# Key table with routing: routing products of two groups behind every second chunk, and the VectorE mixes ahead of the next one-hots

## The chip, the core and the metric

The kernel runs on one core of one Trainium2 chip. A core has a matrix engine (TensorE, PE in the rows, with its weight loads as PEld), VectorE (DVE), ScalarE (ACT), GpSimd (POOL) and SyncE (SP), which issues the loads. Each engine works through its own instruction list in order; they are tied to each other by semaphores alone. The metric is the device time of one execution in microseconds (us), the median of several runs.

## The reference

Two model layers on 256 tokens of width 1024. What the change touches is the last part of the second one, a feed-forward layer with 16,384 experts: a query picks for each of 8 heads the 16 best experts, and each token's result is a gated sum over the chosen ones.

```python
s = jnp.einsum('thpd,hpkd->thpk', q, sub_keys)          # two sets of 128 sub-keys
s_top, i_top = lax.top_k(s, 16)
cand = s_top[:, :, 0, :, None] + s_top[:, :, 1, None, :]
best, pos = lax.top_k(cand.reshape(tc, 8, 256), 16)
expert = ...                                            # i_top[0] * 128 + i_top[1] at pos
gate = jax.nn.softmax(best, axis=-1)
ue, ve = jnp.take(expert_u, expert, axis=0), jnp.take(expert_v, expert, axis=0)
h = jax.nn.gelu(jnp.einsum('thkd,td->thk', ue, xc), approximate=False)
return jnp.einsum('thk,thkd->td', gate * h, ve)
```

## The kernel before

The kernel gathers no expert. It computes H = Gelu(U x) for all 16,384 experts, as 128 chunks of 128 experts against 256 tokens; multiplies it elementwise by a routing matrix that holds the gates of the chosen experts and zero elsewhere; and multiplies the result by the table V in 128 more chunks. U is the key table of the title.

**Chunks.** Each chunk of weights (128 x 1024 fp32, 512 KB) goes through a ring of four buffers (`RING`): SyncE loads `raw`, ScalarE writes the high part `w_hi` (`split`, L538), and `w_lo = raw - w_hi` is made by VectorE (`split`, L1006) or, from chunk 64 of U on, by GpSimd (`lo_part`, L1693). TensorE's `reduce` (L1777 to L1779) does 24 matmuls for a chunk, three for each of 8 blocks: high by high, high by low, low by high. Its result lies in `bank[n % 4]`.

**Routing.** At chunk `TURN_AT` = 57 TensorE turns the chosen indices and gates, so that a column stands for a token. From chunk `DENSE_AT` = 60 on, the routing matrix is made for four tokens at a time: `GROUPS` = 64 groups g, one behind each of the chunks n = 60 + g. For a group:

- VectorE's `hots(g)` (L1570) compares an iota with the indices and writes the one-hots of both halves of the index, `hot[:, g % 2]`; it waits until product g - 2 is done, which read that buffer. `hots_low(g)` (L1577) writes the first one-hots times the low part of the gates, `hot_lo[:, g % 2]`.
- ScalarE's `gates_in(g)` (L919) multiplies the first one-hots by the gates, in four instructions, and signals `hots_gated`.
- TensorE's `dense(g)` (L2316, L2317), the routing product, does 8 matmuls of 128 x 128 in 16 bits into `bank[6 + g % 2]`; it waits for `hots_gated` of its group and for the mix of group g - 2, which read that bank.
- VectorE's `mix(g)` (L1588, L1591) takes the routing matrix of these four tokens to the 128 chunks: it multiplies those chunks of H that are stored already, and writes the bare routing value in place of the others. It waits for `dense(g)` and for the Gelu of chunk 59 + g.
- ScalarE's `h_step(n)` does the Gelu of chunk n: for tokens whose routing is there already in place in the bank (L911), for the others into the arena (L913). VectorE's `late(n)` (L1600) multiplies the first kind by the routing values that stand in the arena, and signals `h_late`; TensorE's chunk n + 4 waits for that before it writes the same bank.

**The order on each engine is the order of the code.** TensorE, for n from 60: chunk n, then `dense(n - 60)`. ScalarE: `split` of chunk n + 4 (which waits until chunk n has been used), `h_step(n)`, `gates_in(n - 60 + 2)`. VectorE: `hots(g + 2)`, `hots_low(g + 2)`, `mix(g)`, `late(n)`. GpSimd: `w_lo`, chunk for chunk. SyncE: loads, each waiting for the `w_lo` that frees its `raw`. Behind the 128 chunks of U the V table follows, 128 chunks of 12 matmuls of 128 x 512 (L2351).

Of the kernel before, what the change touches and what calls it, by code (L numbers as in the profile page):

```python
# [181 lines left out]
def build(nc, ins, out):  # L182
    with ExitStack() as ctx:  # L183
# [199 lines left out]
        DENSE_AT = 60  # L383
        GROUPS = TOK // 4
# [3 lines left out]
        def h_chunk(n, i=0):  # L388

            lo = n < TOP_FIRST  # L390
            part = arena[:, 0:SPLIT] if lo else arena[:, SPLIT:]
            part = part.rearrange("p (g e t) -> p e g t", g=TOK // 4, t=4)
            e = n if lo else n - TOP_FIRST
            return part[:, e] if isinstance(i, int) else part[:, bass.ds(4 * i + e, 1)].rearrange("p a g t -> p (a g) t")

        def h_group(b, i, lo):

            each = (TOP_FIRST if lo else NKEY - TOP_FIRST) * 4
            at = (0 if lo else SPLIT) + b * each
            flat = arena[:, at:at + each] if isinstance(i, int) else arena[:, bass.ds(i * 2 * each + at, each)]  # L400
            return flat.rearrange("p (e t) -> p e t", t=4)

        def by_four(ap):
            return ap.rearrange("p (g t) -> p g t", t=4)
# [590 lines left out]
        def _(dve):  # L995
# [569 lines left out]
            def hots(g):  # L1565

                if g >= 2:
                    dve.wait_ge(S("dense"), g - 1)
                e = bank[4][:, :].rearrange("p (c t s) -> p c t s", c=2, s=1)[:, :, 4 * g:4 * g + 4].broadcast_to([P, 2, 4, 128])
                dve.tensor_tensor(hot[:, g % 2], iota.rearrange("p (c k s) -> p c k s", c=1, k=1).broadcast_to([P, 2, 4, 128]), e, ALU.is_equal)\  # L1570
                   .then_inc(S("hots"), 1)

            def hots_low(g):

                dve.wait_ge(S("hots"), g + 1)
                low = bank[5][:, 4 * g:4 * g + 4].rearrange("p (k s) -> p k s", s=1).broadcast_to([P, 4, 128])
                dve.tensor_tensor(hot_lo[:, g % 2], hot[:, g % 2, 0], low, ALU.mult).then_inc(S("hots_lo"), 1)  # L1577

            def mix(g):

                dve.wait_ge(S("dense"), g + 1)
                dve.wait_ge(S("h_taken"), DENSE_AT + g)
                stored = DENSE_AT + g
                each = bank[6 + g % 2][:, :].rearrange("p (t e) -> p e t", t=4)
                for n0, n1 in ((0, TOP_FIRST), (TOP_FIRST, NKEY)):
                    kept_h, mid = h_group(g, 0, n0 == 0), min(max(stored, n0), n1)
                    if mid > n0:
                        m = dve.scalar_tensor_tensor(kept_h[:, 0:mid - n0], each[:, n0:mid], 1.0 / GATE_SCALE, kept_h[:, 0:mid - n0],  # L1588
                                                     ALU.mult, ALU.mult)
                    if mid < n1:  # L1590
                        m = dve.tensor_scalar(kept_h[:, mid - n0:], each[:, mid:n1], 1.0 / GATE_SCALE, None, ALU.mult)  # L1591
                m.then_inc(S("g_mixed"), 1)

            def late(n):

                built = min((n - DENSE_AT + 1) * 4, TOK)
                dve.wait_ge(S("h_taken"), n + 1)
                dve.wait_ge(S("g_mixed"), built // 4)
                dst = h_chunk(n)[:, 0:built // 4]
                dve.tensor_tensor(dst, by_four(bank[n % RING][:, TOK:TOK + built]), dst, ALU.mult).then_inc(S("h_late"), 1)  # L1600
# [7 lines left out]
                next_split += 1  # L1608
            for n in range(DENSE_AT, NKEY):
                g = n - DENSE_AT  # L1610
                if g + 2 < GROUPS:
                    hots(g + 2)
                    hots_low(g + 2)
                if g < GROUPS:
                    mix(g)
                if n == NKEY - 1:
                    dve.wait_ge(S("g_hi"), 1)
                    dve.tensor_tensor(by_four(f_lo[:, :]), h_chunk(0), by_four(f_hi[:, :].bitcast(F32)), ALU.subtract).then_inc(S("g_lo"), 1)
                late(n)
# [20 lines left out]
            for p in range(4):  # L1640
                n = NKEY - 4 + p
# [133 lines left out]
        def _(pe):  # L1775
# [10 lines left out]
            def reduce(b, o, i=0, per=RING, xh=x_hi, xl=x_lo):  # L1786

                s = b % RING
                pe.wait_ge(lo_ready, b + 1 + per * i)
                for k in range(KT):  # L1790
                    c = slice(k * P, k * P + P)
                    m = three(o, w_hi[:, s, c], w_lo[:, s, c], xh[:, k], xl[:, k], k == 0, k == KT - 1)
                m.then_inc(chunk_used, 1)
# [83 lines left out]
            def score(h):  # L1877
                f, p0, b = h // 2, 64 * (h % 2), h % 2
                pe.wait_ge(S("qk_rotated"), max(f, b) + 1)
                if h >= 2:  # L1880
                    pe.wait_ge(S("pT"), h - 1)
                r = slice(p0, p0 + 64)
                pe.matmul(bank[2 + b][:, 0:128], qkv[r, f, 0:128], qkv[r, 4 + f, 0:128], start=True, stop=True)
                pe.matmul(bank[2 + b][:, 128:384], qkv[r, f, 128:256], qkv[r, 4 + f, :], start=True, stop=True)\
                  .then_inc(S("qk_scored"), 1)
# [151 lines left out]
            def mix(n0, n1):  # L2037

                for n in range(n0, n1):
                    if n < 12:  # L2040
                        pe.wait_ge(S("shifted"), n - 1)
                    elif n < 16:
                        pe.wait_ge(S("mix_taken"), n - 1)
                    elif n < 20:
                        pe.wait_ge(S("conv_in"), n - 15)
                    else:
                        pe.wait_ge(S("shifted"), n - 9)
                    reduce(MIX + n, bank[n % 2][:, 0:TOK])
# [77 lines left out]
            for n, ((l, r), _) in enumerate(GRAM):  # L2126
                for b in range(4):
                    if n == 0 and b == 0:
                        pe.wait_ge(S("shifted"), 14)
                    if n == 0 and b == 1:  # L2130
                        pe.wait_ge(S("tok_major"), 6)
                    if n == 0 and b == 2:
                        pe.wait_ge(S("mixer_made"), BONUS_READ_AT)
                    if n == 0 and b == 3:
                        pe.wait_ge(S("tok_major"), 8)
                    for k in range(4):
                        for c, rc in enumerate(HALF):
                            m = pe.matmul(bank[2 * b + n][rc, k * 64:k * 64 + 64], fm(feat[l], b, k, c), fm(feat[r], b, k, c), start=True, stop=True)
                    m.then_inc(S("gram"), 1)
# [170 lines left out]
            def dense(g):  # L2310
                pe.wait_ge(S("hots_gated"), g + 1)
                if g >= 2:
                    pe.wait_ge(S("g_mixed"), g - 1)
                for k in range(4):
                    o = bank[6 + g % 2][:, k * P:k * P + P]
                    pe.matmul(o, hot[:, g % 2, 0, k], hot[:, g % 2, 1, k], start=True, stop=False)  # L2316
                    m = pe.matmul(o, hot_lo[:, g % 2, k], hot[:, g % 2, 1, k], start=False, stop=True)  # L2317
                m.then_inc(S("dense"), 1)

            for n in range(NKEY):  # L2320
                if n < 4:
                    pe.wait_ge(S("q_taken"), 13 + n)
                elif n - 4 < DENSE_AT:
                    pe.wait_ge(S("h_taken"), n - 3)
                else:
                    pe.wait_ge(S("h_late"), n - 3 - DENSE_AT)
                reduce(EXP_U + n, bank[n % RING][:, 0:TOK])
                if n == 0:
                    score(7)
                if n == TURN_AT:  # L2330
                    pe.wait_ge(S("gate_made"), GATE_DONE_AT)
                    pe.wait_ge(S("scores"), 8)
                    for c in range(2):
                        for a in range(2):
                            pe.transpose(bank[4][:, c * TOK + a * P:c * TOK + a * P + P], isel[:, c, a].rearrange("p h k -> p (h k)"), ident)
                    for a in range(2):
                        m = pe.transpose(bank[5][:, a * P:a * P + P], gate[:, a].rearrange("p h k -> p (h k)"), ident)
                    m.then_inc(S("routing_turned"), 1)
                if 0 <= n - DENSE_AT < GROUPS:
                    dense(n - DENSE_AT)  # L2340

            def v_step(n, i=0, first=False):
# [173 lines left out]
```

## Time and profile before

| | us |
|---|---|
| median of 3 runs | 1424.55 |
| lowest, highest | 1421.94, 1425.15 |
| the profiled execution | 1423.87 |
| its span in the trace | 1422.1 |
| TensorE busy | 1391.2 (98%) |
| VectorE busy | 1004.1 (71%) |
| ScalarE busy | 817.2 (57%) |
| GpSimd busy | 375.1 (26%) |
| first to last routing product | 834.3 to 1047.7 |

The mean granted clock of TensorE is 0.997 of full speed. Engine shares are means over stages with different limits, so a stage is read by its own window. In a timeline a row's time is the start from the beginning of the span, then the busy time; a row with a count holds several instructions in a row. A matmul's busy time includes its way through the array, so matmuls overlap in the rows, and their pitch is read from start to start. VectorE and ScalarE rows can overlap by some hundredths too.

### The profile page before, as it was taken

How to read it: one execution, taken by the hardware profiler on the slowest of the kernel's cores; microseconds unless marked ns; L12 is line 12 of the kernel's file. 1: busy time of each engine (PE TensorE's matmuls, PEld its weight loads, DVE VectorE, ACT ScalarE, POOL GpSimd, SP SyncE). 2: the span in 40 equal slices, each digit the busy share in tenths (PEclk: the TensorE clock that was granted, in tenths of full speed). 3: DMA queues.
4: the chain of work that ended last, by engine and by line, in shares of the span. 5: the costliest groups of instructions: out<-in, count | busy, mean ns of one | idle time of the engine just before them, and what ended most of it. 6: DMA issues, size and time to landing. Idle time of an engine off the chain costs nothing. (4 is left out here: it accounts for less than half of the span.)

```text
span 1422.1 us, 31492 instructions
## 1 busy us (share of the span) xinstructions
PE 1391.2 (98%) x11808; PEld 1297.8 (91%) x11808; DVE 1004.1 (71%) x1843; ACT 817.2 (57%) x1560; POOL 375.1 (26%) x201
## 2 busy tenths in 40 slices
PE   8999999999999999999999999999999999999998
PEld 8989989999979998899999999999998888888886
DVE  5588757878777587579965978888865555555554
ACT  6454656556557694455444567777765555554443
POOL 0620000000000392077883037676760000000000
PEclk9999999999999999999999999999999999999999
DMA  8456466667634201444555554444455555555552
GB/s 311 158 207 235 172 242 235 241 237 265 241 124 136 97 5 47 149 165 167 188 178 193 178 165 163 152 161 152 161 185 200 192 192 193 192 195 191 197 191 65
DMA packets 70756, 253.01 MB, mean 178 GB/s; under 512 B 7664, under 2 KB 9968, under 8 KB 70128
## 3 DMA queue, kind: packets, MB, share of 16 engines
q1 hardware_dynamic: 69488, 245.40, 50.1%
q10 hardware_dynamic: 1152, 5.98, 1.1%
q8 instruction: 83, 1.36, 0.4%
q14 instruction: 33, 0.27, 0.1%
HBM read 249.25 MB, written 2.10 MB: 177 GB/s over the span
## 5 line engine op out<-in xcount | busy, mean ns | idle before, releaser
L1777 PE MATMUL bank<-x_pair,w_hi 128*128 128x256 f32 x2120 | 613.2, 289 | 9.7 <-DVE x_pair L1050 3.0
L1778 PE MATMUL bank<-x_pair,w_hi 128*128 128x256 f32 x2120 | 599.0, 283 | 0.0
L1779 PE MATMUL bank<-x_pair,w_lo 128*128 128x256 f32 x2120 | 598.8, 282 | 0.0
L538 ACT ACTIVATE w_hi<-raw 128x1024 fp32r<-128x1024 f32 x416 | 438.1, 1054 | 191.8 <-PE bank L2351 166.9
L1006 DVE TENSOR_TENSOR w_lo<-raw,w_hi 128x1024 fp32r<-128x1024 f32 x297 | 365.1, 1231 | 218.0 <-ACT w_hi L538 215.0
L1777 PEld LDWEIGHTS bank<-x_pair,w_hi 128*128 128x128 f32 x2120 | 405.5, 191 | 19.2 <-issue 5.1
L1778 PEld LDWEIGHTS bank<-x_pair,w_hi 128*128 128x128 f32 x2120 | 405.9, 191 | 0.2
L1779 PEld LDWEIGHTS bank<-x_pair,w_lo 128*128 128x128 f32 x2120 | 405.5, 191 | 0.0
L1693 POOL TENSOR_TENSOR w_lo<-raw,w_hi 128x1024 fp32r<-128x1024 f32 x119 | 285.6, 2401 | 224.2 <-ACT w_hi L538 150.2
L2351 PE MATMUL bank<-w_hi,x_pair 128*128 128x512 f32 x984 | 263.1, 389 | 0.0
L2351 PEld LDWEIGHTS bank<-w_hi,x_pair 128*128 128x128 f32 x984 | 184.7, 188 | 38.4
L1741 POOL TENSOR_TENSOR arena<-arena 128x512 f32<-128x512 f32 x38 | 47.2, 1276 | 407.5 <-ACT arena L817 407.5
L2351 PE MATMUL bank<-w_lo,x_pair 128*128 128x512 f32 x492 | 151.4, 389 | 0.0
L2351 PEld LDWEIGHTS bank<-w_lo,x_pair 128*128 128x128 f32 x492 | 92.3, 188 | 19.1
L919 ACT ACTIVATE hots<-hots,i0T 128x128 f16<-128x128 f16 x256 | 81.7, 390 | 48.8 <-DVE hots L1577 48.8
L1770 POOL TENSOR_TENSOR arena<-xres,vec 128x1024 f32<-128x1024 f32 (+1 forms) x2 | 2.9, 1468 | 348.1 <-DVE xres L1655 348.1
L1570 DVE TENSOR_TENSOR hots<-kept,bank 128x1024 f16<-128x1024 f32 x64 | 78.1, 1221 | 18.1 <-PE bank L2317 18.0
L913 ACT ACTIVATE arena<-bank 128x256 f32<-128x256 f32 (+32 forms) x123 | 39.6, 322 | 89.0 <-PE bank L1779 89.0
L1777 PE MATMUL bank<-f_hi,w_hi 128*128 128x256 f32 x184 | 52.4, 285 | 1.0 <-DVE f_lo L1238 1.0
L1624 DVE TENSOR_TENSOR x_pair<-arena,x_pair 128x256 fp32r<-128x256 f32 x127 | 53.3, 420 | 0.0
L1778 PE MATMUL bank<-f_lo,w_hi 128*128 128x256 f32 x184 | 52.1, 283 | 0.0
L1779 PE MATMUL bank<-f_hi,w_lo 128*128 128x256 f32 x184 | 52.1, 283 | 0.0
(351 smaller groups left out, 1553.9 us busy)
## 6 DMA issues: line engine op xcount, KB each, us to landing
raw<-in_u SPq DMA_DIRECT2D x128, 512.0 KB, 3.2
raw<-in_v SPq DMA_DIRECT2D x128, 512.0 KB, 3.2
raw<-in_w_in SPq DMA_DIRECT2D x54, 512.0 KB, 4.2
arena<-in_ada SPq DMA_DIRECT2D x48, 512.0 KB, 4.8
raw<-in_w_up SPq DMA_DIRECT2D x44, 512.0 KB, 4.8
raw<-in_w_down SPq DMA_DIRECT2D x22, 512.0 KB, 3.7
raw<-in_w_out SPq DMA_DIRECT2D x16, 512.0 KB, 4.4
raw<-in_w_q SPq DMA_DIRECT2D x16, 512.0 KB, 3.2
```

The lines of the kernel that those rows point to most:

```text
L538: act.activation(w_hi[:, s], raw[:, s], ACT.Copy).then_inc(hi_ready, 1)
L913: m = act.activation(h_chunk(n)[:, built // 4:], by_four(b[:, built:TOK]), ACT.Gelu)
L919: m = act.activation(hot[:, g % 2, 0, k], hot[:, g % 2, 0, k], ACT.Copy, scale=gT[:, 4 * g + k:4 * g + k + 1])
L1006: dve.tensor_tensor(w_lo[:, s], raw[:, s], w_hi[:, s].bitcast(F32), ALU.subtract).then_inc(lo_ready, 1)
L1570: dve.tensor_tensor(hot[:, g % 2], iota.rearrange("p (c k s) -> p c k s", c=1, k=1).broadcast_to([P, 2, 4, 128]), e, ALU.is_equal)\
L1624: dve.tensor_tensor(by_four(x_lo[:, n % 4]), h_chunk(n, i), by_four(x_hi[:, n % 4].bitcast(F32)), ALU.subtract)\
L1693: pool.tensor_tensor(w_lo[:, b % RING], raw[:, b % RING], w_hi[:, b % RING].bitcast(F32), ALU.subtract)\
L1741: pool.tensor_tensor(co[:, v], co[:, v], tap_product[:, 2 * (m % 3):2 * (m % 3) + 2], ALU.add).then_inc(S("tap_added"), 1)
L1777: pe.matmul(o, w, xh, start=start, stop=False, skip_group_check=True)
L1778: pe.matmul(o, w, xl, start=False, stop=False, skip_group_check=True)
L1779: return pe.matmul(o, wl, xh, start=False, stop=stop_, skip_group_check=True)
L2351: m = pe.matmul(bank[4 + 2 * a + half][:, :], left, right[:, s, half * 512:half * 512 + 512], start=begins, stop=False, skip_group_check=True)
```

## The change

TensorE issues no routing product behind an even group's chunk, and both products, the even group's and the odd one's, behind the odd group's chunk. On VectorE `mix(g)` comes ahead of `hots(g + 2)` and `hots_low(g + 2)` instead of behind them. Nothing is added or removed, and the waits inside the functions stay as they are.

```diff
             for n in range(DENSE_AT, NKEY):
                 g = n - DENSE_AT
+                if g < GROUPS:
+                    mix(g)
                 if g + 2 < GROUPS:
                     hots(g + 2)
                     hots_low(g + 2)
-                if g < GROUPS:
-                    mix(g)
...
-                if 0 <= n - DENSE_AT < GROUPS:
+                if 0 <= n - DENSE_AT < GROUPS and (n - DENSE_AT) % 2:
+                    dense(n - DENSE_AT - 1)
                     dense(n - DENSE_AT)
```

## Rows read from the trace of the kernel before

**Rows 1.** Busy time by window: us in it, busy of each engine, clock, DMA share, GB/s

```profile
850.00:950.00 100.00, 100.00 (x951) 98.71 (x950) 84.92 (x179) 76.50 (x208) 71.29 (x30) 1.00 0.46 159
```

**Rows 2.** Totals of the waits, 800 to 1100 us: us, times, longest

```profile
ACT hots L919 <- DVE hots L1577: 48.8, 62, 1.8
...
DVE hots L1570 <- PE bank L2317: 18.0, 58, 0.5
```

**Rows 3.** Timeline of TensorE around two products: start us, us, instruction

```profile
932.21 0.28 PE L1779 MATMUL bank<-x_pair,w_lo 128*128 128x256 f32 x1
932.34 0.23 PE L2316 MATMUL bank<-hots 128*128 128x128 f16 x1
...
932.77 0.36 PE L1777 MATMUL bank<-x_pair,w_hi 128*128 128x256 f32 x1
932.97 0.28 PE L1778 MATMUL bank<-x_pair,w_hi 128*128 128x256 f32 x1
...
935.59 0.28 PE L1779 MATMUL bank<-x_pair,w_lo 128*128 128x256 f32 x1
935.72 0.23 PE L2316 MATMUL bank<-hots 128*128 128x128 f16 x1
...
936.12 0.22 PE L2317 MATMUL bank<-hots 128*128 128x128 f16 x1
```

**Rows 4.** Timeline of TensorE behind the last group, two matmuls 31 steps apart

```profile
1054.23 0.28 PE L1777 MATMUL bank<-x_pair,w_hi 128*128 128x256 f32 x1
...
1057.95 0.28 PE L1778 MATMUL bank<-x_pair,w_hi 128*128 128x256 f32 x1
```

**Rows 5.** Timeline of VectorE: an early overlap, then one whole period

```profile
839.25 0.16 DVE L1600 TENSOR_TENSOR arena<-bank,arena 128x4 f32<-128x4 f32 x1
839.33 1.21 DVE L1570 TENSOR_TENSOR hots<-kept,bank 128x1024 f16<-128x1024 f32 x1
...
932.99 1.22 DVE L1570 TENSOR_TENSOR hots<-kept,bank 128x1024 f16<-128x1024 f32 x1 [0.32 <-PE bank L2317]
934.25 0.69 DVE L1577 TENSOR_TENSOR hots<-hots,bank 128x512 f16<-128x512 f16 x1
934.86 0.58 DVE L1588 SCALAR_TENSOR_TENSOR arena<-bank,arena 128x288 f32<-128x288 f32 x2
935.36 0.31 DVE L1591 TENSOR_SCALAR arena<-bank 128x156 f32<-128x156 f32 x1
935.77 0.28 DVE L1600 TENSOR_TENSOR arena<-bank,arena 128x120 f32<-128x120 f32 x1
936.37 1.22 DVE L1570 TENSOR_TENSOR hots<-kept,bank 128x1024 f16<-128x1024 f32 x1 [0.32 <-PE bank L2317]
```

**Rows 6.** Groups by line, 834 to 1050 us: busy us, mean ns, idle before

```profile
L1600 DVE TENSOR_TENSOR arena<-bank,arena 128x4 f32<-128x4 f32 (+31 forms) x64 | 18.8, 294 | 7.0 <-ACT arena L913 0.4
```

**Rows 7.** Timeline of ScalarE in the same period

```profile
932.78 1.04 ACT L538 ACTIVATE w_hi<-raw 128x1024 fp32r<-128x1024 f32 x1
933.73 0.25 ACT L911 ACTIVATE bank<-bank 128x120 f32<-128x120 f32 x1
933.92 0.26 ACT L913 ACTIVATE arena<-bank 128x136 f32<-128x136 f32 x1
934.97 1.28 ACT L919 ACTIVATE hots<-hots,i0T 128x128 f16<-128x128 f16 x4 [0.80 <-DVE hots L1577]
936.16 1.05 ACT L538 ACTIVATE w_hi<-raw 128x1024 fp32r<-128x1024 f32 x1
```

**Rows 8.** Timeline where TensorE waits for VectorE, at the first V chunk

```profile
1058.36 2.09 DVE L1618 TENSOR_TENSOR f_lo<-arena,f_hi 128x256 fp32r<-128x256 f32 x1
...
1060.50 0.73 PE L2351 MATMUL bank<-w_hi,f_hi 128*128 128x512 f32 x2 [1.07 <-DVE f_lo L1618]
1061.08 0.62 PE L2351 MATMUL bank<-w_lo,f_hi 128*128 128x512 f32 x2
1061.54 0.62 PE L2351 MATMUL bank<-w_hi,f_lo 128*128 128x512 f32 x2
```

**Rows 9.** Timeline of GpSimd in the same period

```profile
933.98 2.39 POOL L1693 TENSOR_TENSOR w_lo<-raw,w_hi 128x1024 fp32r<-128x1024 f32 x1 [0.99 <-ACT w_hi L538]
```

## The prediction

> **What bounds the kernel now.** I looked for the stretch first: the products of the changed loop, L2316 and L2317, lie between 834.3 and 1047.7 us. The busy time by windows shows TensorE busy for all of 850 to 950 us, at the full granted clock, with VectorE at 85, ScalarE at 77 and GpSimd at 71 of 100 us [rows 1]. So here every us of the time is TensorE's. The totals of the waits come next: no wait of TensorE stands among them, while VectorE waits 58 times for a routing product (18.0 us) and ScalarE 62 times for the one-hots' low part (48.8 us) [rows 2]. These two are followers with slack, and the question is how much slack the new order leaves them.
>
> The period is read from TensorE's own timeline [rows 3]: routing product to routing product 935.72 - 932.34 = 3.38 us, so 6.76 us for two groups. The first two matmuls of a chunk behind a product are 0.20 us apart (932.77 to 932.97), the next 22 steps take 2.62 us (0.119 each), from the last to the product 0.13, and from the product's first matmul to the next chunk 0.43. Inside the product the pitch is (936.12 - 935.72)/7 = 0.057.
>
> **The change on TensorE.** No matmul is added or removed; 64 products still follow 64 chunks, but one change of kind in and out falls away for each pair. In the new order a pair is: first chunk 0.20 + 2.62 + 0.12 to the next chunk = 2.94; second chunk 23 steps x 0.119 + 0.13 = 2.87; products 0.43 + 8 x 0.057 = 0.89. Sum 6.70, or 0.06 less than 6.76. A stretch without products has a pitch of 3.72/31 = 0.120 instead of 0.119 [rows 4]; on the 45 ordinary steps of a pair that is up to 0.05, and leaves a gain of 0.01. I take 0.05, nearer the first end, because rows 3 are of this stretch: P = 6.71 us for a pair, 32 pairs, **-1.6 us** (bounds -0.3 and -1.9). That is all that TensorE can give.
>
> **The change on the followers.** Group g needs hot[g % 2], which group g - 2 used. Before, product g and product g + 2 were two full periods apart, with one group's one-hots to make in each. Now products 2p and 2p+1 are issued together, and *both* groups 2p+2 and 2p+3 must be made between the end D of product 2p and the start of product 2p+3. Until now their work could begin a whole chunk earlier for the even one. The chain from D, in VectorE's program order: mix(2p), hots(2p+2), hots_low, late, mix(2p+1), hots(2p+3), hots_low, then ScalarE's gates_in(2p+3), then the product.
>
> Prices, all start to start. A product's last matmul ends at 936.12 + 0.22 = 936.34 and VectorE starts at 936.37: 0.03. hots to hots_low 1.26, hots_low to mix 0.61, mix 0.81 (934.86 to 935.67), behind which late waits for it and starts 0.10 later; late 0.28 [rows 3, 5]. Where nothing waits, the next instruction starts 0.08 before the end of the last: late ends at 839.25 + 0.16 = 839.41, the next hots starts at 839.33 [rows 5]. In the new order hots stands behind mix and waits for nothing new, so mix costs 0.81 - 0.08 = 0.73 in place of 0.91; this is what the swap on VectorE brings. late has a mean of 0.294 over the stretch [rows 6], so 0.21 behind the overlap (0.08 at the first groups, 0.33 at the last). hots_low ends at 934.94 and gates_in starts at 934.97: 0.03; its four instructions take 1.28 [rows 7]. From ScalarE or VectorE to TensorE 0.05 (1060.45 to 1060.50), and the first matmul pair behind such a wait takes 0.58 in place of 0.46, because its weights were not loaded ahead: 0.12 [rows 8], of which I take half, 0.06, the gated weights being 16-bit (bounds 0 and 0.12).
>
> C = 0.03 + (0.73 + 1.26 + 0.61 + 0.21) + (0.73 + 1.26 + 0.69) + 0.03 + 1.28 + 0.05 + 0.06 = 6.94 us. What TensorE leaves without a stall is the pair less the overlap of the last matmul: 6.71 - 0.22 + 0.06 = 6.55. The chain is **too long by c = 0.39 us** (0.26 at the first pairs, 0.51 at the last).
>
> A stall before product 2p+3 doesn't cost c each time. It moves the whole of the next pair, also product 2p+4, but the chain of product 2p+5 begins at product 2p+2, which ran before the stall; it has then P plus the stall. So the stall of a pair is c less that of the pair in front, and the mean is c/2 = 0.195. For 31 pairs that have a pair in front: **+6.0 us**. Net +6.0 - 1.6 = +4.4.
>
> **What else moves, at nothing.** ScalarE must now do gates_in(2p+2) ahead of the split and the Gelu of chunk 61+2p: from D, 0.03 + 0.73 + 1.26 + 0.69 + 0.03 = 2.74 until it starts, 1.19 to the split, 0.95 and 0.45 to the end of the Gelu: 5.33 [rows 7]. VectorE's second hots_low ends at 0.03 + 2.81 + 2.68 = 5.52, so ScalarE is free 0.19 earlier and VectorE is the later one; that 0.19 is the cover, and if it were gone, each us beyond it would count half, as above. Queued behind gates_in(2p+2) is late(61+2p), which VectorE reaches about at 5.4 and whose bank TensorE wants at chunk 65+2p, at about 6.71 + 0.46 + 2.94 = 10.1. GpSimd's w_lo of the same chunk (2.39 us [rows 9]) would end near 7.4. Both have over 2.5 us. The loads on SyncE's queue wait for that w_lo and are for four chunks on. The last four chunks and the stage after them are reached by the same waits as before.
>
> **Sum.** Profiled execution 1423.87 (span 1422.1) + 4.4 = 1428.3; that execution lies 0.68 under the median of the three runs, 1424.55, so 1424.55 + 4.4 = **1428.9 us**. If P is at its other end, 6.75, c is 0.35 and the gain 0.3: +5.1, so P hardly matters; what TensorE saves is half given back. C decides: 0.15 either way (some 0.04 on each of four steps) is 2.3 us. The case's own range is 1426.5 to 1431.5.
>
> **Rivals.**
> A, *the chain fits, not slower*. C is 0.39 shorter than worked out, at VectorE (for instance, overlap also between hots and hots_low, or a shorter mix) or at ScalarE's 1.28. From C = 6.55 on, TensorE never stalls and only its gain is left: 1424.55 - 1.6 = 1422.9. For it: VectorE's idle time before each hots (0.32) shows slack [rows 5]; against it: that slack is for one group after one chunk, and the gate time on ScalarE is now behind two groups. Chance 0.20; between A and the forecast, with c about 0.15, 0.08.
>
> B, *the swap brings nothing on VectorE*. The 0.10 behind mix isn't late's wait but mix's own tail, so hots behind it starts at 0.91 and not 0.73. C grows by 0.36 to 7.30, c to 0.75: 31 x 0.375 - 1.6 = +10.0, so 1434.6. Against it: late is of the same kind, from PSUM to SBUF, and hots overlaps it by 0.08 [rows 5]. Chance 0.12. The Trainium skill (VectorE: DVE Perf Modes, The DRAIN you can't avoid) says that a VectorE instruction does not start before the pipe of the last one is empty and that a semaphore between them costs nothing extra; by that rule the order would make no difference and B would hold. The trace does not agree: 0.10 with a wait, -0.08 without.
>
> C, *faster by over 0.2%*: no stall, and the changes of kind cost over 0.09 a pair, more than rows 3 hold (0.08 at the first matmul, 0.01 before the product, 0.03 the other way behind it). Chance 0.05.
>
> **How the numbers follow.** Forecast 0.55, A 0.20, between 0.08, B 0.12, C 0.05. About 0.2%, 2.85 us, is what a measurement of this kernel can tell from no change. Of the forecast's 0.55, 0.06 lies below 1427.4. Slower: 0.49 + 0.12 + 0.01 of the between = 0.62; same: 0.20 + 0.07 + 0.06 = 0.33; faster 0.05. The range reaches down to A and up to where B begins: 1422.6 to 1433.0, which leaves out B, C and little else.
>
> **What would show it.** Products in pairs 6.9 us apart on average, and among TensorE's waits a new one before L2316, released by ScalarE's L919, some 15 to 31 times and about 6 us in total, perhaps every second pair with 0.4 us; late then grows with g. VectorE: hots 0.73 behind mix's start. TensorE's gain: 0.05 in pairs without a stall. ScalarE's first gates_in of a pair at D + 2.74, its second 0.03 behind VectorE. Wrong: no such wait (A), 0.91 (B), or gates_in(2p+3) released by ScalarE's own queue.

## The result, and the profile after

The changed kernel takes 1427.86 us (median of 15 runs, 1426.5 to 1430.64) against 1424.63 for the kernel before (15 runs). The ratio is 1.0024 with a 95% interval of 1.0015 to 1.0032: **slower by some 3.4 us** by the ratio, 2.1 to 4.6; the medians differ by 3.2. The forecast was 1428.9 within 1422.6 to 1433.0.

The totals of the waits from 834 to 1060 us (us in all, times, longest) show the new wait on TensorE's weight load in front of the products, which the kernel before hasn't, and VectorE waiting once for a pair instead of once for a group:

```profile
ACT hots L919 <- DVE hots L1577: 53.8, 51, 3.9
DVE arena L1588 <- PE bank L2317: 38.6, 32, 1.4
PEld bank L2316 <- ACT hots L919: 3.8, 20, 0.2
```

TensorE's timeline over one pair of products (start us, us), the lines that answer to [rows 3]:

```profile
934.15 0.23 PE L2316 MATMUL bank<-hots 128*128 128x128 f16 x1
...
934.56 0.22 PE L2317 MATMUL bank<-hots 128*128 128x128 f16 x1
934.72 0.10 PEld L2316 LDWEIGHTS bank<-hots 128*128 128x128 f16 x1
934.72 0.23 PE L2316 MATMUL bank<-hots 128*128 128x128 f16 x1
...
934.79 0.22 PE L2317 MATMUL bank<-hots 128*128 128x128 f16 x1
```

The even product's last matmul starts at 934.56; the odd one's first should follow 0.06 later and comes after 0.16. That 0.10 is the stall of this pair. The first products of pairs start at 838.63, 845.34, 852.23, 858.96, 865.86 and so on to 1051.33: pitches of 6.71, 6.89, 6.73, 6.90 at the start, 6.93 and 6.91 at the end, a mean of 212.70/31 = 6.861. Where there is no stall the pair takes 6.71 (the P of the prediction). The gap in the middle of the 16 matmuls, where the odd product begins, is 0.06 and 0.23 in turn at the start and 0.24 to 0.27 in every pair at the end; in 29 of the 32 pairs it is over 0.07, so the 20 waits in the list above aren't all of them.

VectorE over the pair before that, to be read against [rows 5]:

```profile
927.93 0.58 DVE L1588 SCALAR_TENSOR_TENSOR arena<-bank,arena 128x288 f32<-128x288 f32 x2 [1.23 <-PE bank L2317]
928.43 0.32 DVE L1591 TENSOR_SCALAR arena<-bank 128x168 f32<-128x168 f32 x1
928.67 1.21 DVE L1570 TENSOR_TENSOR hots<-kept,bank 128x1024 f16<-128x1024 f32 x1
929.91 0.69 DVE L1577 TENSOR_TENSOR hots<-hots,bank 128x512 f16<-128x512 f16 x1
930.52 0.26 DVE L1600 TENSOR_TENSOR arena<-bank,arena 128x108 f32<-128x108 f32 x1
930.70 0.57 DVE L1588 SCALAR_TENSOR_TENSOR arena<-bank,arena 128x288 f32<-128x288 f32 x2
931.19 0.32 DVE L1591 TENSOR_SCALAR arena<-bank 128x164 f32<-128x164 f32 x1
931.42 1.21 DVE L1570 TENSOR_TENSOR hots<-kept,bank 128x1024 f16<-128x1024 f32 x1
932.67 0.69 DVE L1577 TENSOR_TENSOR hots<-hots,bank 128x512 f16<-128x512 f16 x1
933.27 0.27 DVE L1600 TENSOR_TENSOR arena<-bank,arena 128x112 f32<-128x112 f32 x1
934.81 0.59 DVE L1588 SCALAR_TENSOR_TENSOR arena<-bank,arena 128x288 f32<-128x288 f32 x2 [1.27 <-PE bank L2317]
```

And ScalarE in the same stretch, against [rows 7]:

```profile
930.63 1.28 ACT L919 ACTIVATE hots<-hots,i0T 128x128 f16<-128x128 f16 x4 [1.49 <-DVE hots L1577]
931.82 1.04 ACT L538 ACTIVATE w_hi<-raw 128x1024 fp32r<-128x1024 f32 x1
932.77 0.24 ACT L911 ACTIVATE bank<-bank 128x112 f32<-128x112 f32 x1
932.95 0.27 ACT L913 ACTIVATE arena<-bank 128x144 f32<-128x144 f32 x1
933.39 1.28 ACT L919 ACTIVATE hots<-hots,i0T 128x128 f16<-128x128 f16 x4 [0.17 <-DVE hots L1577]
```

The whole chain can be laid end to end. It begins where product 2p ends, at 927.68 + 0.22 = 927.90:

```profile
927.68 0.22 PE L2317 MATMUL bank<-hots 128*128 128x128 f16 x1
```

VectorE starts 0.03 later. From start to start mix takes 0.74, hots(2p+2) 1.24, hots_low 0.61, late 0.18, the second mix 0.72 and hots(2p+3) 1.25. The second hots_low ends at 933.36, gates_in runs from 933.39 to 934.67, and product 2p+3 starts at 934.72. That is 6.82 us, where TensorE leaves 6.55. VectorE then stands still for 1.27 us, and ScalarE stood still for 1.49 before the gates_in of group 2p+2, at 930.63: neither is short of time, the chain is too long.

### The profile page after: what moved, and what is told of

The parts are those of the page before. It is cut to its first block and busy times, and to the rows that moved or that the text cites. A ratio compares the mean times of both kernels' runs of the same rounds, so it can differ in the third digit from the quotient of the medians.

```text
span 1426.9 us, 31492 instructions
## 1 busy us (share of the span) xinstructions
PE 1395.9 (98%) x11808; PEld 1299.5 (91%) x11808; DVE 995.8 (70%) x1843; ACT 817.2 (57%) x1560; POOL 375.0 (26%) x201
## 5 line engine op out<-in xcount | busy, mean ns | idle before, releaser
L919 ACT ACTIVATE hots<-hots,i0T 128x128 f16<-128x128 f16 x256 | 81.8, 391 | 54.9 <-DVE hots L1577 53.8
L1588 DVE SCALAR_TENSOR_TENSOR arena<-bank,arena 128x240 f32<-128x240 f32 (+57 forms) x115 | 37.4, 362 | 38.6 <-PE bank L2317 38.6
L1624 DVE TENSOR_TENSOR x_pair<-arena,x_pair 128x256 fp32r<-128x256 f32 x127 | 53.1, 419 | 0.0
```

The lines of the kernel that those rows point to most:

```text
L919: m = act.activation(hot[:, g % 2, 0, k], hot[:, g % 2, 0, k], ACT.Copy, scale=gT[:, 4 * g + k:4 * g + k + 1])
L1624: dve.tensor_tensor(by_four(x_lo[:, n % 4]), h_chunk(n, i), by_four(x_hi[:, n % 4].bitcast(F32)), ALU.subtract)\
```

## The experiments

Each run names its place in the changed loop; ratios are to the kernel before on the same chip, and the pair's pitch (the time from one pair of products to the next) is the mean from the first product of the first pair to that of the last, 31 pairs on, in the profiled execution.

**The two halves of the change.** Only the pairs, with VectorE as before:

```diff
-                if 0 <= n - DENSE_AT < GROUPS:
+                if 0 <= n - DENSE_AT < GROUPS and (n - DENSE_AT) % 2:
+                    dense(n - DENSE_AT - 1)
                     dense(n - DENSE_AT)
```

> Only TensorE's part of the change: both products behind every second chunk, and VectorE in the old order (hots, hots_low, mix, late). Theory (the chain from product 2p to product 2p+3 sets the stall): the second mix now stands behind the second hots_low, outside the chain, which is 0.03 + 1.25 + 0.61 + 0.91 + 0.21 + 1.25 + 0.69 + 0.03 + 1.28 + 0.05 = 6.3 us against the 6.55 that TensorE leaves. No stall, every pair 6.71 us instead of 6.76, and the time 1.6 us below the kernel before: a ratio of 0.999. Rival (pairing costs on TensorE or ScalarE whatever VectorE's order): still +3 us, ratio 1.002, and a wait before L2316 on ScalarE.

Measured: 1423.35 us, ratio 0.9986 (0.9975 to 0.9996); the pair's pitch is 6.707 throughout, and no wait of TensorE is left from 834 to 1060 us. VectorE waits for the product in front of hots now:

```profile
DVE hots L1570 <- PE bank L2317: 21.6, 31, 1.3
```

Only the swap on VectorE:

```diff
+                if g < GROUPS:
+                    mix(g)
                 if g + 2 < GROUPS:
                     hots(g + 2)
                     hots_low(g + 2)
-                if g < GROUPS:
-                    mix(g)
```

> Only VectorE's part: mix ahead of the next one-hots, one product behind each chunk. Theory: a product has two chunks to wait for its one-hots, the chain per group is 0.03 + 0.73 + 1.25 + 0.69 + 0.03 + 1.28 + 0.05 = 4.1 us of 6.2, so nothing: within 0.5 us of the kernel before. VectorE's idle time per group rises from 0.32 to about 0.5. Rival (the order on VectorE costs TensorE something by itself): +1 us or more.

Measured: 1424.76 us, ratio 1.0008 (0.9999 to 1.0017); the pitch of the products is 3.380, as before, with no stall, and VectorE's wait is 31.4 us in 61 times, 0.51 each. So the pairs alone gain a little, the swap alone does nothing that the trace shows, and together they lose. The rival in which pairs cost whatever VectorE's order is falls.

**Which mix.** The changed kernel with mix ahead of the one-hots in odd groups only, then in even groups only:

```diff
-                if g < GROUPS:
+                if g < GROUPS and g % 2 == 1:   # the other run: == 0
                     mix(g)
                 if g + 2 < GROUPS:
                     hots(g + 2)
                     hots_low(g + 2)
+                if g < GROUPS and g % 2 != 1:   # the other run: != 0
+                    mix(g)
```

> Products in pairs; mix ahead of the one-hots for odd groups only. The chain then holds both mixes and late's wait behind the first: 0.03 + 1.24 + 0.61 + 0.91 + 0.19 + 0.72 + 1.24 + 0.69 + 0.03 + 1.28 + 0.05 = 6.99 us against 6.82. Theory: c = 0.46, so +0.085 x 31 = +2.6 us over the changed kernel, ratio to the kernel before 1.004. Rival (the price lies in having the even mix first): as the run with pairs alone, 0.999.

Measured: 1430.96 us, ratio 1.0047 (1.0031 to 1.0062), pitch 6.958: 0.097 over the changed kernel, where 0.085 was expected. On VectorE's timeline the mix with late behind it takes 930.22 - 929.30 = 0.92, and with hots behind it 931.13 - 930.41 = 0.72:

```profile
929.30 0.57 DVE L1588 SCALAR_TENSOR_TENSOR arena<-bank,arena 128x288 f32<-128x288 f32 x2
929.80 0.32 DVE L1591 TENSOR_SCALAR arena<-bank 128x168 f32<-128x168 f32 x1
930.22 0.27 DVE L1600 TENSOR_TENSOR arena<-bank,arena 128x108 f32<-128x108 f32 x1
930.41 0.57 DVE L1588 SCALAR_TENSOR_TENSOR arena<-bank,arena 128x288 f32<-128x288 f32 x2
930.90 0.32 DVE L1591 TENSOR_SCALAR arena<-bank 128x164 f32<-128x164 f32 x1
931.13 1.21 DVE L1570 TENSOR_TENSOR hots<-kept,bank 128x1024 f16<-128x1024 f32 x1
```

> Products in pairs; mix ahead of the one-hots for even groups only. VectorE's chain loses the second mix: its last hots_low ends 4.75 us behind product 2p. Then ScalarE is the later one: 2.73 us to the even gates_in, 2.59 to the end of the Gelu of chunk 61+2p, so gates_in(2p+3) starts at 5.3 and the product at 6.6, against 6.55. Theory: the second mix is what costs, so nearly all comes back: pairs of 6.71 to 6.74, ratio to the kernel before 0.999 to 1.0, and no VectorE wait in front of the odd gates_in. Rival (the even mix ahead is what costs): as the changed kernel, 1.0024.

Measured: 1423.01 us, ratio 0.9982 (0.9973 to 0.9991), a little under the 0.999 expected; the pitch of 6.716 is as expected. ScalarE's timeline shows that it has become the later of the two: the odd gates_in starts 0.10 before the Gelu in front of it ends, with no idle time ahead.

```profile
934.41 0.27 ACT L913 ACTIVATE arena<-bank 128x144 f32<-128x144 f32 x1
934.58 1.26 ACT L919 ACTIVATE hots<-hots,i0T 128x128 f16<-128x128 f16 x4
```

The second mix decides whether the pair fits: with it behind the odd one-hots there is no stall, wherever the even one stands. The place of the even mix matters only once the pair doesn't fit (6.861 against 6.958). This kernel and the one with pairs alone both beat the kernel before and the changed one; between the two the runs don't tell.

**Where in VectorE's list, and how much.** One more VectorE instruction for each pair, inside the chain or outside:

```diff
+            def filler():
+                dve.tensor_copy(hots_at_xres[:, 3328:3584], gT[:, :])
...
                 if g + 2 < GROUPS:
                     hots(g + 2)
                     hots_low(g + 2)
+                    if g % 2 == 0:          # inside
+                        filler()
                 late(n)
+                if g % 2 and g + 2 < GROUPS:    # outside
+                    filler()
```

> The changed kernel with one more VectorE instruction for each pair, a copy of 128 x 256 fp32 to 16 bits, between hots_low(2p+2) and late(60+2p), inside the chain; its start-to-start time f I estimate at 0.25 to 0.35 us. Theory: c rises by f, the stall by f/2 on average: with f = 0.3, +4.6 us over the changed kernel (31 x 0.15), pairs of 7.01 us. Rival 1 (each stall is the whole excess): +9.3 us. Rival 2 (the stall isn't VectorE's chain but ScalarE's): 0 to +1.

> The same VectorE instruction once for each pair, but behind late(61+2p), where VectorE waits 1.2 us for product 2p+2. Theory: 0, within 0.5 us of the changed kernel, and VectorE's wait before mix falls from about 1.2 to 0.9 us. Rival (VectorE is short of time, rather than a chain too long): +4 us as in the run before.

Measured: 1456.38 us inside (ratio 1.0220, 1.0206 to 1.0234) and 1448.11 outside (1.0175, 1.0162 to 1.0189). Both misses, by the size of the instruction: it isn't 0.3 us but 1.7 to 2.2, except at the first pairs. The timelines of VectorE and GpSimd in the run with it inside:

```profile
934.83 1.79 DVE L1603 CAST hots<-i0T 128x256 f16<-128x256 f32 x1
936.54 0.25 DVE L1600 TENSOR_TENSOR arena<-bank,arena 128x100 f32<-128x100 f32 x1
```

```profile
934.07 2.41 POOL L1698 TENSOR_TENSOR w_lo<-raw,w_hi 128x1024 fp32r<-128x1024 f32 x1 [2.04 <-ACT w_hi L538]
```

With f = 936.54 - 934.83 = 1.71 the same theory gives c (the chain's excess over what TensorE leaves) = 0.27 + 1.71 = 1.98 and a pair of 6.71 + 0.99 = 7.70; from the odd group's hots of one pair to that of the next, 929.72 to 937.44, it is 7.72. Outside, VectorE's 5.5 us a pair and 2.02 of the copy make 7.51, more than the pair, and VectorE becomes the bound: mix follows mix at 7.51 without idle time. So the pair of runs doesn't tell what it was made for. The copy was made small by letting it read PSUM:

```diff
-                dve.tensor_copy(hots_at_xres[:, 3328:3584], gT[:, :])
+                dve.tensor_copy(hots_at_xres[:, 3328:3584], bank[5][:, 0:TOK])
```

> As the third run, but the added VectorE copy (128 x 256 to 16 bits) reads PSUM in place of SBUF, so that it has no cause to wait for GpSimd: 0.42 us busy as the cast of L1560, 0.34 start to start. In the changed kernel the chain measured 6.82 us, so c = 0.29 (the first pairs less, the last more). Theory: c = 0.63, half of it in each pair instead of 0.145, so +0.17 x 31 = +5.3 us over the changed kernel, ratio to the kernel before 1.006. Rival (full excess in each pair): +10.5. Rival (the copy is slow wherever it reads): +25 as in the third run.

> The same copy from PSUM behind late(61+2p), outside the chain. VectorE waits 1.2 us there in the changed kernel. Theory: within 0.5 us of the changed kernel, ratio to the kernel before 1.0024. Rival (VectorE's amount of work counts, not the chain): +5 us as in the run with it inside.

Measured inside: 1435.67 us, ratio 1.0068 (1.0052 to 1.0083), pitch 7.021, 0.160 over the changed kernel where 0.17 was expected. Outside: 1428.33 us, ratio 1.0028 (1.0018 to 1.0038), pitch 6.862, as in the changed kernel; VectorE's wait before mix goes from 38.6 to 28.3 us. The copy takes 0.33 from start to start:

```profile
928.06 0.42 DVE L1603 CAST hots<-bank 128x256 f16<-128x256 f32 x1
928.39 0.25 DVE L1600 TENSOR_TENSOR arena<-bank,arena 128x100 f32<-128x100 f32 x1
```

Inside, 0.33 more in the chain makes the pair 7.021 - 6.861 = 0.160 longer, **half of it**, and 1.71 makes it (7.72 - 6.86) = 0.86 longer, half again. The same instruction some places further down costs nothing. Two rivals fall: that the whole excess is paid in each pair, and that VectorE's amount of work counts while it has idle time left.

**ScalarE's cover.**

```diff
                 if 2 <= n - DENSE_AT + 2 < GROUPS:
+                    if (n - DENSE_AT) % 2:
+                        for k in range(2):
+                            at = 3328 + (n // 2 % 3 * 2 + k) * P
+                            act.activation(hots_at_xres[:, at:at + P], gT[:, 0:P], ACT.Copy)
                     gates_in(n - DENSE_AT + 2)
```

> The changed kernel with two more ScalarE copies of 128 x 128 between the Gelu of chunk 61+2p and gates_in(2p+3), some 0.30 us each start to start. ScalarE waits 0.17 us there for VectorE. Theory: that 0.17 hides a part, 0.43 goes into the chain and half of it into the time: 0.215 x 31 = +6.7 us over the changed kernel, ratio to the kernel before 1.007. Rival (no cover, ScalarE is in the chain already): +9.3. Rival (ScalarE has slack): 0.

Measured: 1429.79 us, ratio 1.0045 (1.0031 to 1.0059), pitch 6.911. Less than expected, again by the size of the filler: both copies together take 0.40, not 0.60, as their instructions overlap.

```profile
933.49 0.27 ACT L913 ACTIVATE arena<-bank 128x144 f32<-128x144 f32 x1
933.66 0.49 ACT L945 ACTIVATE hots<-i0T 128x128 f16<-128x128 f32 x2
934.06 1.27 ACT L919 ACTIVATE hots<-hots,i0T 128x128 f16<-128x128 f16 x4
```

Product 2p was done at 928.44 here (VectorE's first hots at 929.21 less 0.77), so gates_in starts 5.62 behind it against 5.49 in the changed kernel: 0.13 in the chain, 0.065 expected in the pair, 0.050 found. So 0.27 of the filler is hidden, where 0.17 was expected: ScalarE's idle time of 0.17, and 0.10 because gates_in starts that much before the Gelu's end where nothing holds it back. The rest counts half. By the pitch this is +1.5 us over the changed kernel (31 x 0.050); the two ratios differ by 3.0 us, with intervals that just overlap, so the size is read from the pitch. The rival without cover asks for 0.20 in the pair and falls.

**Buffer or order.** A third set of one-hots, so that hots(2p+2) no longer needs product 2p:

```diff
+        more = sb("more_hots", [P, 512], F16)
+        hot_sets = [hot[:, 0], hot[:, 1], hots_at_xres[:, 3072:4096].rearrange("p (c k s) -> p c k s", c=2, k=4)]
+        low_sets = [hot_lo[:, 0], hot_lo[:, 1], more[:, 0:512].rearrange("p (k s) -> p k s", k=4)]
...
-                if g >= 2:
-                    dve.wait_ge(S("dense"), g - 1)
+                if g >= 3:
+                    dve.wait_ge(S("dense"), g - 2)
...
```

In the part left out, hots, hots_low, gates_in and dense take their set by g % 3.

> The changed kernel with three sets of one-hots in place of two, so that hots(2p+2) needs product 2p-1 only and not product 2p. Theory: no change, ratio 1.0024, because in VectorE's order mix(2p) stands in front and waits for product 2p anyway: it is the order, not the buffer, that ties the chain to product 2p. Rival (the buffer is what ties it): the stall goes, ratio 0.999.

Measured: 1428.06 us, ratio 1.0026 (1.0017 to 1.0036), pitch 6.864, and the same two waits:

```profile
DVE arena L1591 <- PE bank L2320: 38.5, 32, 1.4
...
PEld bank L2319 <- ACT hots L922: 3.8, 20, 0.2
```

VectorE still waits in mix (L1591 in this kernel), which stands first in its list. In this order the two buffers aren't what ties the chain to product 2p.

## Why the prediction held, and where it was off

The stated range reaches down to rival A, in which nothing stalls, so the time alone would not bear out the mechanism. The trace and the runs above do.

*TensorE's gain.* Forecast P = 6.71 for a pair, measured 6.707 with the pairs alone, against 6.760 before: 0.053 a pair, -1.6 us over 31 pairs, as forecast.

*The chain as what comes late next.* Right: the new wait stands before L2316, released by gates_in (L919), 20 times in the list of waits. ScalarE's even gates_in starts at 930.63 - 927.90 = 2.73 (2.74 forecast) and the odd one 0.03 behind VectorE, where the prediction put them. The runs with one mix moved and with the filler at two places show it, not only the reading. One reading of the prediction was too wide: it found no wait of TensorE among those from 800 to 1100 us, but that list has two at the first V chunk (1.3 and 1.1 us, the stretch of [rows 8]). In the stretch of the products there is none, and the argument needs no more.

*The price of the swap.* mix with hots behind it takes 0.74 and 0.72 (0.73 forecast), with late behind it 0.92. Rival B, in which the order makes no difference, falls. It isn't late that starts late behind anything, either: behind the filler from PSUM, 928.06 + 0.42 = 928.48, it starts at 928.39. So the 0.18 to 0.20 belong to late standing right behind the mix that it waits for. The Trainium skill (VectorE: DVE Perf Modes, The DRAIN you can't avoid) says that the next instruction doesn't start until the pipe is empty and that a semaphore between two costs nothing extra, and adds that one that is not held starts earlier. The trace agrees with the addition, 0.08 to 0.09 before the end of the one in front, and not with a wait that costs nothing. What the prediction didn't say is that this saving is no help here: the swap takes 0.18 off VectorE's steps and puts a second mix of 0.73 into the chain. The parts are all in its sum; the comparison with the old order of VectorE, whose chain is 6.3 and fits, was not drawn. It would have shown that the pairs alone gain.

*The size of c.* This is the term that was off: 0.39 forecast, 6.82 - 6.55 = 0.27 in the pair shown, and 2 x (6.861 - 6.707) = 0.31 as the mean. Of the 0.12 missing in the pair shown (6.94 - 6.82), half is the price of a weight load not made ahead, 0.06, taken as half of what the load of 32-bit weights showed in [rows 8]; the pitch behind the wait is 0.07 against an ordinary 0.06 (934.72 to 934.79), so 0.01. VectorE's hots make 0.03 of the rest, 1.24 and 1.25 to the next start instead of 1.26 each, and late another 0.03: it takes 0.18 in this pair, where the prediction put its mean of 0.21.

*Half the excess.* Right, and the runs bear it at three sizes: 0.33 gave 0.160, 1.71 gave 0.86, and the 0.20 that the first mix takes longer with late behind it gave 0.097. The mechanism shows in the changed kernel itself: a pair's stall is c less that of the pair in front, so any two neighbours add up to c. At the start the stalls (the gap in the middle less 0.06) are 0 and 0.17 in turn, in the pair shown and the one in front 0.10 and 0.15, at the end 0.19 and 0.21. So c grows from 0.17 to 0.40, where 0.26 to 0.51 was forecast.

*The sum.* (6.861 - 6.707) x 31 = 4.8 of stalls in place of 6.0, less 1.6: +3.1 us by the trace, +3.2 by the medians, +4.4 forecast. Rival A needed c = 0, and rival C a dearer change of kind besides; neither came.

## What to carry to other kernels

When work on the bounding engine is put into batches, the busy totals of the engines that follow it don't tell whether they keep up. Add up, in program order and over all the engines in the loop, what must run from the work that releases the chain to the work that needs it, and keep out of the chain what can stand behind it. An instruction moved within one queue can then cost or save time without any engine being short of it. How much depends on where the next chain begins: here it begins at a product issued ahead of the stall, and half the excess is paid in each pair. Two edits that look like partners should be timed apart, since here one of them alone was the gain.

## What the hardware showed unasked

A VectorE copy of 128 x 256 from fp32 to 16 bits, both in SBUF, takes 0.28 us where GpSimd is idle (at 844.36 in the run with it inside) and 1.7 to 2.2 beside GpSimd's 2.4-us instruction (1.21 once). It ends when GpSimd's does: the copy runs from 934.83 to 936.62, GpSimd's from 934.07 to 936.48; in the run with it outside, the copy ends at 935.88 and GpSimd's at 935.74. All 61 copies of the two runs that overlap an instruction of GpSimd end 0.13 to 0.16 behind it, wherever they start. The same copy from PSUM takes 0.41 to 0.42 in all 62 cases of the other two runs, 61 of them beside GpSimd. The Trainium skill (SBUF — State Buffer, SBUF: two separate sides) says that VectorE, in a two-port mode or with two inputs in SBUF, and GpSimd lock the port pair that they share for a whole instruction, and that the other one blocks fully; the trace agrees, with some 0.14 us from the end of one to the end of the other. VectorE's steps in the changed loop each read PSUM, and none of them shows this. L1618 in [rows 8], with both inputs in SBUF, looks like the same case: it takes 2.09 us and ends at 1060.45, 0.29 behind GpSimd's instruction (1057.79 to 1060.16), while the same subtraction of the next V chunks at L1624, of the same shape, takes 0.42 on average with GpSimd idle. No run was made that moves it.
